# A hybrid attention block on eight cores: incoming state from hi/lo operands of single heads, an earlier third piece of x^T, and VectorE folding the first squares

## The edit

The incoming state is computed head by head. The transposed sums are stored so that hi and lo of one head lie side by side (a stationary operand of 128 columns), and hi and lo of a ring slot lie in one tensor, so that one matmul takes both as its moving operand. Each product of a k-tile, pair and side is one matmul that gives all four partial products, lo x lo included, in different quarters of a bank; VectorE and ScalarE then pick out and add the parts (`states`, `first_state_out`). The order around it changes: the state reads stand after output unit (1, 0), and VectorE and ScalarE take units and splits of the output projection in another order. At the start x^T of the first three tiles comes in three early pieces of 256 columns and a late rest of 256, where it was two pieces and a rest of 512. The folds of the first squares move from GpSimd to VectorE, between weight units. At the end the squares of the last piece are made and summed by one VectorE instruction, where ScalarE squared and VectorE scaled and added. Row constants share one semaphore.

```diff
@@ -46,7 +46,7 @@
...
-FIRST, HALVES = 2, 4
+FIRST, HALVES, FIRST_X = 2, 4, 3
...
@@ -137,8 +137,8 @@
...
-        w_hi = [alloc(f"w_hi{i}", [P, 2 * HALF], F32R) for i in range(RING)]
-        w_lo = [alloc(f"w_lo{i}", [P, 2 * HALF], F32R) for i in range(RING)]
+        w_both = [alloc(f"w_both{i}", [P, 2, 2 * HALF], F32R) for i in range(RING)]
+        w_hi, w_lo = ([v[:, i, :] for v in w_both] for i in range(2))
...
         def own_dense(pe, g, i):
 
             for t in range(OWN if g == "q" else OWN + 1):
-                pe.wait_ge(xt_lo_ready, t + 1)
+                pe.wait_ge(*((first_lo, (OWN + 1) * i + t + 1) if i < FIRST_X else (xt_lo_ready, t + 1)))
                 if g == "q":
                     ins = dense(pe, g, i, t, t)
                 else:
...
@@ -469,14 +470,14 @@
                 act.wait_ge(xt_loaded[t], 16)
             nc.scalar.activation(xt_squares[t], xt_landing(t), ACT.Square).then_inc(ss_ready, 1)
 
-        def fold(pool, t):
-
-            pool.wait_ge(ss_ready, t + 1)
+        def fold(dve, t):
+
+            dve.wait_ge(ss_ready, t + 1)
             for i, n in enumerate((HALF, 2 * P, P)):
                 if i:
-                    pool.wait_ge(folded, 3 * t + i)
+                    dve.wait_ge(folded, 3 * t + i)
                 v = xt_squares[t]
...
+                nc.vector.tensor_tensor(v[:, 0:n], v[:, 0:n], v[:, n:2 * n], ALU.add).then_inc(folded, 1)
 
...
@@ -509,7 +510,7 @@
             nc.gpsimd.tensor_tensor(rstd[:, m:m + 1], ms[:, m:m + 1], neg_half[:, 0:1], ALU.pow).then_inc(rstd_ready, 1)
 
         def split_xt_hi(act, n):
-            c = slice(HALF if n <= EDGE else 0, D)
+            c = slice(FIRST_X * 2 * P if n <= EDGE else 0, D)
...
@@ -580,7 +581,7 @@
 
             pe.wait_ge(w_lo_ready, UNIT_OF[("kg", i)] + 1)
             if i > 0:
-                pe.wait_ge(xt_lo_ready, OWN)
+                pe.wait_ge(*((first_lo, (OWN + 1) * i + OWN + OWN + 1) if i == 1 else (xt_lo_ready, OWN)))
             for t in range(OWN):
                 x_h, x_l = xt_parts(t)
                 for k in range(3 * i, min(3 * i + 3, KT)):
...
@@ -1049,14 +1050,21 @@
                 if k % 2 == 1:
                     ins.then_inc(at_ready, 1)
 
+        def at_block(i, blocks):
+
+            a = 4 * (i % 2)
+            return at_half[i // 2][:, a:a + 4, blocks, :]
+
+        def sums_of(i):
+            return bank[:, B_SUM + i, :].rearrange("p (a b n) -> p a b n", b=2, n=DK)
+
         def at_split_hi(act, i):
             act.wait_ge(at_ready, i + 1)
-            nc.scalar.activation(at_hi[:, i * HALF:(i + 1) * HALF], bank[:, B_SUM + i, :], ACT.Copy).then_inc(at_hi_ready, 1)
+            nc.scalar.activation(at_block(i, slice(0, 4, 3)), sums_of(i), ACT.Copy).then_inc(at_hi_ready, 1)
 
         def at_split_lo(dve, i):
-            c = slice(i * HALF, (i + 1) * HALF)
             dve.wait_ge(at_hi_ready, i + 1)
-            nc.vector.tensor_tensor(at_lo[:, c], bank[:, B_SUM + i, :], at_hi[:, c].bitcast(F32),
+            nc.vector.tensor_tensor(at_block(i, slice(1, 3)), sums_of(i), at_block(i, slice(0, 4, 3)).bitcast(F32),
                                     ALU.subtract).then_inc(at_lo_ready, 1)
 
         def first_state(pe, i):
...
             pe.wait_ge(at_lo_ready, i + 1)
             if i == 0:
                 pe.wait_ge(gg_out, OWN)
-            hi, lo = unit_ready(pe, "gv", i)
+            unit_ready(pe, "gv", i)
+            both = w_both[slot_of("gv", i)]
+            at = (at_hi, at_lo)[i // 2]
             for p in range(2):
                 for j in range(2):
-                    k = 2 * i + j
-                    a = slice(k * GK + p * P, k * GK + (p + 1) * P)
-                    v = slice(j * HALF + p * 2 * DV, j * HALF + (p + 1) * 2 * DV)
-                    ins = three_pass(bank[:, B_S0 + p, 0:2 * DV], at_hi[:, a], at_lo[:, a], hi[:, v], lo[:, v],
-                                     k == 0, k == KT - 1)
+                    for side in range(2):
+                        a = 4 * DK * (4 * (i % 2) + 2 * j + p) + 2 * DK * side
+                        v = j * HALF + (2 * p + side) * DV
+                        first = i == 0 and j == 0 and p == 0
+                        ins = nc.tensor.matmul(bank[:, B_S0 + side, p * 2 * DV:(p + 1) * 2 * DV], at[:, a:a + 2 * DK],
+                                               both[:, :, v:v + DV], start=first, stop=i == 3 and j == 1,
+                                               skip_group_check=True)
             ins.then_inc(unit_used, 1)
 
...
@@ -1099,40 +1111,44 @@
                                            start=True, stop=True)
             ins.then_inc(u_ready, 1)
 
+        def state_parts(side, rows, part):
+
+            v = bank[rows * DK:(rows + 1) * DK, B_S0 + side, :].rearrange("p (a b v) -> p a b v", a=2, b=2)
+            return v[:, :, part, :]
+
         def first_state_out(act):
 
             act.wait_ge(*released[("gv", 3)])
-            act.wait_ge(own_exp, 2)
-            for p in range(2):
-                for j in range(2):
-                    r, g = slice(j * DK, (j + 1) * DK), 2 * p
-                    ins = nc.scalar.activation(state[r, 0, p, :], bank[r, B_S0 + p, j * DV:(j + 1) * DV], ACT.Copy,
-                                               scale=chunk_g[r, g:g + 1])
-            ins.then_inc(s0_out, 1)
+            for side in range(2):
+                nc.scalar.activation(state[side * DK:(side + 1) * DK, 1, :, :], state_parts(side, 1 - side, 0),
+                                     ACT.Copy).then_inc(s0_out, 1)
 
         def states(dve):
 
+            dve.wait_ge(*released[("gv", 3)])
+            for side in range(2):
+                nc.vector.tensor_copy(state[side * DK:(side + 1) * DK, 0, :, :], state_parts(side, side, 1)).then_inc(state_ready, 1)
+            for side in range(2):
+                v = state[side * DK:(side + 1) * DK, 0, :, :]
+                dve.wait_ge(state_ready, side + 1)
+                nc.vector.tensor_tensor(v, state_parts(side, side, 0), v, ALU.add).then_inc(state_ready, 1)
+            dve.wait_ge(s0_out, 2)
+            dve.wait_ge(state_ready, 4)
+            nc.vector.tensor_tensor(state[:, 0, :, :], state[:, 0, :, :], state[:, 1, :, :], ALU.add).then_inc(state_ready, 1)
             dve.wait_ge(u_ready, 1)
-            dve.wait_ge(s0_out, 1)
+            dve.wait_ge(own_exp, 2)
             for c in range(CHUNKS):
                 t, i = divmod(c, 2)
-                if c > 0:
-                    dve.wait_ge(state_ready, 2 * c)
+                dve.wait_ge(state_ready, 5 + 2 * c)
                 for p in range(2):
                     update = bank[:, B_U + i, t * 2 * DV + p * DV:t * 2 * DV + (p + 1) * DV]
-                    g = t * 4 + p * 2 + i
-                    if c == 0:
-                        ins = nc.vector.tensor_tensor(state[:, c, p, :], update, state[:, c, p, :], ALU.add)
-                    else:
-                        ins = nc.vector.scalar_tensor_tensor(out=state[:, c, p, :], in0=state[:, c - 1, p, :],
-                                                             scalar=chunk_g[:, g:g + 1], in1=update, op0=ALU.mult,
-                                                             op1=ALU.add)
-                    ins.then_inc(state_ready, 1)
+                    g = p * 2 if c == 0 else t * 4 + p * 2 + i
+                    nc.vector.scalar_tensor_tensor(out=state[:, c, p, :], in0=state[:, max(c - 1, 0), p, :],
+                                                   scalar=chunk_g[:, g:g + 1], in1=update, op0=ALU.mult,
+                                                   op1=ALU.add).then_inc(state_ready, 1)
 
         def state_reads(pe, t):
-            pe.wait_ge(state_ready, 4 * t + 4)
-            if t == 0:
-                pe.wait_ge(s0_out, 1)
+            pe.wait_ge(state_ready, 5 + 4 * t + 4)
             for i in range(2):
                 c = 2 * t + i
...
+
+        def last_squares(dve):
+
+            t, c = PIECES[4]
+            dve.wait_ge(fin_added, 5)
+            dve.wait_ge(ms2_ready, 2 * OWN + 4)
+            nc.vector.tensor_tensor_reduce(out=hs[:, t, c], in0=x_own[:, t, c], in1=x_own[:, t, c], scale=1.0 / D,
+                                           scalar=ms2[:, 1, t, 1:2], op0=ALU.mult, op1=ALU.add,
+                                           accum_out=ms2[:, 1, t, 2:3]).then_inc(ss2_ready, 1)
 
         def final_mean(dve, p):
...
 
         def final_rstd(pool, t):
-            pool.wait_ge(ms2_ready, 2 * OWN + (5 if t else 2))
+            pool.wait_ge(ms2_ready, 2 * OWN + (4 if t else 2))
+            if t == 1:
+                pool.wait_ge(ss2_ready, 2 * OWN + 5)
...
                 load_half(sp, 3, 0)
                 load_half(sp, 3, 1)
                 units(N_KG + 0)
+                load_first(sp, 2, 0)
+                load_first(sp, 2, 1)
+                units(N_KG + 1)
+                load_first(sp, 2, EDGE)
+                units(N_KG + 2)
                 load_xt(sp, 0)
```

(114 more changed lines are left out.)

## The computation

```python
hn = rms_norm(h, norm1_w)                                  # h: meta tokens, then x
sq, sk, sv, gq, gk, gv, gg, glr = split(hn @ w_in)
swa_out = swa_sink_attention(sq, sk, sv, sinks, valid)      # window of 128, 8 query heads
log_a = log_sigmoid(glr @ gla_gate_w2 + gla_gate_b) / 16    # 4 heads, key dim 64, value dim 128
# gated linear attention, per head and chunk of 64 frames:
#   S_c = diag(G_c) S_(c-1) + U_c,  U_c = kdec_c^T v_c,  o = q S_c
gla_o = rms_norm(chunk_causal_gla(gq, gk, gv, log_a, valid), gla_norm_w) * silu(gg)
h = h + concat(swa_out, gla_o) @ w_out
hn2 = rms_norm(h, norm2_w)
h = h + (silu(hn2 @ w_gate) * (hn2 @ w_up)) @ w_down        # 1024 -> 2816 -> 1024
return rms_norm(h, final_norm_w)
```

## Where the time went without the edit

| what | value |
|---|---|
| measured time, median of 3 | 400.79 us (400.29 to 401.23) |
| the profiled execution | 400.21 us, span of its slowest core 398.4 us |
| TensorE busy | 388.6 us, 98% of the span |
| VectorE, ScalarE, GpSimd busy | 280.4, 238.2, 38.8 us |
| VectorE busy from 30 to 40 us | 9.93 of 10 us |
| share of the last-ending chain | TensorE 87%, DMA 3%, issue 3%, VectorE 2% |
| granted TensorE clock | 0.995 to 0.998 on every core |
| the small matmuls of `sum_squares` begin | 36.65 us |
| output projection begins, state reads begin | 182.27 us, 185.26 us |
| the last store is issued | 395.17 us |

### Its profile

One profiled execution on the slowest core, in us unless ns is written; L12 is line 12 of the kernel. 1 busy time (PEld: TensorE's weight loads), 2 busy tenths in 40 slices (PEclk: granted clock), 3 DMA queues, 4 the chain that ended last, 5 costly groups with the idle time before them and its releaser, 6 DMA issues.

```text
span 398.4 us, 6183 instructions; the slowest of 8 cores (396.1 to 398.4 us)
## 1 busy us (share of the span) xinstructions
PE 388.6 (98%) x2257; PEld 332.8 (84%) x2257; DVE 280.4 (70%) x449; ACT 238.2 (60%) x421; POOL 38.8 (10%) x54
## 2 busy tenths in 40 slices
PE   8989999999999999999999999999999999999994
PEld 4768988899899888898888888888888888888883
DVE  2779978878888856768867576666666666666644
ACT  4684499788877646757456555555555555555523
POOL 0055101223131200200200000000000000000001
PEclk9999999999999999999999999999999999999998
DMA  8984952594884065526635965555565655654002
GB/s 199 296 275 139 254 188 89 151 293 146 251 229 150 0 191 186 159 97 189 201 112 180 267 184 193 172 203 190 181 199 178 202 190 185 201 174 151 2 0 106
DMA packets 21517, 69.27 MB, mean 174 GB/s; under 512 B 2672, under 2 KB 3952, under 8 KB 21488
## 3 DMA queue, kind: packets, MB, share of 16 engines
q1 hardware_dynamic: 20752, 67.70, 54.9%
q10 hardware_dynamic: 736, 1.18, 1.2%
HBM read 67.83 MB, written 1.05 MB: 173 GB/s over the span
## 4 chain that ended last, share of the span: by engine, by line
PE 87%; DMA 3%; issue 3%; SPq 2%; DVE 2%; ACT 2%; POOL 0%; ACTq 0%
PE bank L373 19%; PE bank L374 18%; PE bank L375 18%; PE bank L1365 17%; PE bank L1370 9%; DMA stage<-in_w 3%; PE bank L770 1%; PE bank L778 1%; SPq L350 1%; SPq L530 1%; DVE w_lo L342 1%; PE bank L665 0%; PE bank L1289 0%; ACT w_hi L333 0%; PE bank L686 0%
## 5 line engine op out<-in xcount | busy, mean ns | idle before, releaser
L1365 PE MATMUL bank<-xo,w_hi 128*128 128x512 f32 x216 | 53.9, 392 | 0.1
L340 DVE TENSOR_TENSOR w_lo<-stage,w_hi 128x1024 fp32r<-128x1024 f32 x36 | 44.1, 1225 | 14.0 <-ACT w_hi L331 12.8
L373 PE MATMUL bank<-wkg_hi,xt_lo 128*128 128x272 f32 (+2 forms) x158 | 50.6, 320 | 0.0
L375 PE MATMUL bank<-wkg_hi,xt_hi 128*128 128x272 f32 (+2 forms) x158 | 49.9, 316 | 0.0
L374 PE MATMUL bank<-wkg_lo,xt_hi 128*128 128x272 f32 (+2 forms) x158 | 49.8, 315 | 0.0
L331 ACT ACTIVATE w_hi<-stage 128x1024 fp32r<-128x1024 f32 x36 | 38.0, 1057 | 17.4 <-PE bank L375 17.3
L340 DVE TENSOR_TENSOR wkg_lo<-stage,wkg_hi 128x1024 fp32r<-128x1024 f32 x26 | 32.8, 1263 | 18.6 <-ACT wkg_hi L331 18.6
L1365 PEld LDWEIGHTS bank<-xo,w_hi 128*128 128x128 f32 x216 | 39.4, 188 | 7.7 <-issue 0.3
L373 PE MATMUL bank<-w_hi,xo 128*128 128x512 f32 (+1 forms) x96 | 37.6, 392 | 2.2 <-DVE w_lo L342 1.8
L375 PE MATMUL bank<-w_hi,xo 128*128 128x512 f32 (+1 forms) x96 | 36.6, 382 | 0.0
L374 PE MATMUL bank<-w_lo,xo 128*128 128x512 f32 (+1 forms) x96 | 36.6, 381 | 0.0
(11 more groups left out here) (258 smaller groups left out, 858.4 us busy)
## 6 DMA issues: line engine op xcount, KB each, us to landing
stage<-in_w SPq DMA_DIRECT2D x70, 512.0 KB, 4.5
lead<-in_w SPq DMA_DIRECT2D x16, 512.0 KB, 4.5
xt_in<-in_xt SPq DMA_DIRECT2D x14, 512.0 KB, 5.6
stage<-in_x SPq DMA_DIRECT2D x9, 512.0 KB, 5.6
x_in<-in_x SPq DMA_DIRECT2D x6, 512.0 KB, 6.7
stage<-in_first_w SPq DMA_DIRECT2D x4, 256.0 KB, 8.7
x_own<-in_x SPq DMA_DIRECT2D x2, 512.0 KB, 6.9
stage<-in_w SPq DMA_DIRECT2D x2, 408.0 KB, 11.1
```

Of the source, the lines that this page charges most:

```text
L340: ins = nc.vector.tensor_tensor(lo, stage[STAGE_OF[n]][:, c], hi.bitcast(F32), ALU.subtract)
L373: nc.tensor.matmul(o, a_l, b_h, start=first, stop=False)
L375: return nc.tensor.matmul(o, a_h, b_h, start=False, stop=last)
L1365: nc.tensor.matmul(bank[:, b, :], hi[:, k * P:(k + 1) * P], n2[:, k, :, :].rearrange("p s n -> p (s n)"), start=k == 0, stop=False)
```

## Measured

New time over old: 0.9963, so close to no change.

Measured together with the kernel before, the changed kernel took 399.21 us (median of 7, 398.39 to 399.93) against 400.29 us (median of 7, 399.96 to 401.23). The ratio is 0.9963, interval 0.9948 to 0.9978: faster by 0.37%, which is 1.5 us (0.0037 x 400.29), with 0.9 to 2.1 us inside the interval; the two medians themselves lie 1.1 us apart, inside it too. 1.9 us had been forecast.

A forecast was written before the change was run, and what follows sets the result against it. The prediction took TensorE, busy for 98% of the span, to bound the kernel. It summed 400.8 - 1.6 (state) - 0.1 (start) - 0.2 (end) = 398.9 us, range 397.9 to 400.4.

The forecast's parts named there:

- the 16 matmuls: Incoming state on TensorE: 32 matmuls of 256 columns in place of 48, 0.12 us each, removing 1.9 us.
- The new waits behind the state: After the incoming state: VectorE has little idle time, so 0.3 us of new waits, leaving net -1.6 us.
- VectorE's copies and additions: Incoming state on VectorE: two copies and three additions ahead of the updates, some 1.6 us.
- The start: Up to the squares' matmuls: early waits turn into a wait there, net 0 to 0.3 us gained, taken as -0.1.
- the folds' cost on VectorE: Start: three folds cost VectorE 4.2 us; some 4 us come back from faster remainders without GpSimd folding.
- the way to 401.8 us: Start: VectorE stays slow without GpSimd's folds, squares' matmuls wait some 3 us longer, state reads late; chance of slower 0.05.
- The squares' matmuls: Start on TensorE: these small matmuls wait for the third fold and again begin near 36.5 to 37 us.
- A wait on the third fold: Start: the third fold stands behind the kvg remainder on VectorE, so the squares' small matmuls wait for it.
- The end: Last piece's squares: one VectorE instruction of about 0.45 us replaces 0.7 us of ScalarE square and VectorE addition, -0.2 us.

## Afterwards

### Why the prediction was right, and where it missed

The forecast was 398.9 us, 1.9 us less, in a range of 397.9 to 400.4. It came out at 399.21 us, and 1.5 us less against the kernel before in the same runs.

**The main cause is the 16 matmuls that the incoming state no longer needs.** That step was right in mechanism and size. One stationary operand of hi and lo of one head against hi and lo of the weights gives in 32 matmuls what took 48; each costs 0.12 us before and after, so 16 x 0.12 = 1.9 us. The stretch that holds them fell from 10.3 to 8.4 us. With 16 unused matmuls put back into the changed kernel it was 10.3 us again and the kernel was no longer faster than before, but 0.27% slower (interval 0.13 to 0.41%). With the new state alone put into the kernel before, start and end as they were, the stretch was 8.4 us too; what that kernel takes in total at full clock was not measured.

**The new waits behind the state were put at 0.3 us; they are 0.7 us.** The term was mis-sized, and the place was wrong. VectorE's copies and additions had been taken as 1.6 us more; it spends 4.9 us on the state in place of 2.3, 2.6 us more. The state reads and the output projection took no harm (24.2 us from the first update to the norm's transposes, before and after). But the first residual addition starts 19.4 us after the first update in place of 17.6 (core 0: 197.07 - 177.6 against 198.02 - 180.4), behind two remainders of feed-forward weights, and so TensorE finds the normed rows late: 25.9 us from the norm's transposes to the first turned unit, 25.2 before. With these two remainders moved behind the first residual, it started 17.6 us after the update again and the stretch was 25.4 us. That shows the cause of 0.5 of the 0.7 us; the rest stays open.

**The start was put at 0.1 us of gain; in the two profiles it is a loss of 0.3 us at the first weighted values, and no difference could be measured.** That the folds' cost on VectorE would roughly be paid by faster remainders was right: three folds take 3 x 1.4 = 4.2 us, and on core 1 the remainders of this stretch fell by 4.3 us (6.1 to 4.2, 5.2 to 3.6 and 2.2 to 1.4 us for its three groups; a single one of 128x512 on average from 1065 to 747 ns). With the folds put back on GpSimd in the changed kernel they took 1047 ns again. So the way to 401.8 us that had been kept open, a VectorE that stays slow, did not come. The Trainium skill, page "SBUF — State Buffer", section "Who interferes with whom", states that a VectorE instruction with two inputs in SBUF contends with a GpSimd instruction that reads SBUF. These remainders and folds are such a pair, and the trace agrees.

The step that failed is when and where TensorE would wait. The squares' matmuls had been expected near 36.5 to 37 us; they began at 34.3 to 35.4 us, 1.3 us earlier than before in the median, and TensorE's waits on weight remainders fell from 1.7 to 0.6 us (medians of the cores; the row from which 1.8 us had been read has 2.1, 1.8 and 0.3). A wait on the third fold came as forecast (on five cores, up to 0.7 us), but a second one followed that had not been seen: VectorE makes the first means some 3.8 us after TensorE has come to the squares, in place of 1.9, the scales come later, and TensorE stands 0.5 to 0.6 us for the first softmax. From the means to the first weighted values it is 25.95 to 25.98 us on every core of the changed kernel, so it is the means that set them; before it was 26.2 us and more, and what was equal on all cores was the 28.1 us from the squares. Core 2 shows it best, since TensorE came at 34.3 us in both kernels. VectorE's means, before and after:
```profile
36.13 0.16 DVE L491 TENSOR_SCALAR ms<-bank 128x3 f32<-128x3 f32 x1
```
```profile
38.15 0.15 DVE L492 TENSOR_SCALAR ms<-bank 128x3 f32<-128x3 f32 x1
```
Its first weighted values began at 62.4 us before and 64.1 after. Put alone into the kernel before, the folds on VectorE gave a ratio of 1.0003 (0.9983 to 1.0023) and the third early piece 1.0011 (0.9987 to 1.0035). The wait on the softmax came with either of them: with the folds on six of the eight cores, with the piece on the two where TensorE reached the squares first (34.1 and 34.3 us). So it is not the folds' doing alone.

**The end was put at 0.2 us; the chain shortened by 0.14 us.** From its start to the end of the read of its accumulator the VectorE instruction takes 0.48 us, in place of 0.71 for the square on ScalarE and the addition on VectorE, and 0.09 of these 0.23 us go again ahead of it and behind it. From the last addition to the end of the span it is 5.6 us in place of 6.1; the other 0.4 us lie behind GpSimd's power, in the last scaling and the store, which the change does not touch. On another chip the whole was 5.7 us with the new end and 5.9 to 6.0 us with the old one.

The sum from the traces: 1.9 - 0.7 - 0.3 + 0.5 = 1.4 us, the difference of the median spans (397.95 - 396.55) and within the measured 0.9 to 2.1 us. That the forecast of 1.9 us lay near it is in part luck: the state brought 0.4 us less than the 1.6 forecast and the start 0.4 us less than its 0.1, and the end gave back 0.3 us more than its 0.2, most of it where nothing was changed. What stays open: with the 16 matmuls put back, measured on another chip, the kernel was 1.1 us slower than before (0.5 to 1.6), of which the traces name 0.7 around the norm, less what the end saves. The median span of the cores differs by 0.9 us there (397.7 against 396.8). The rest would lie in the start, but on that chip the kernel before has no trace, and the two halves of the start measured alone are each within their noise.

### What to carry to other kernels

When a product of split operands covers several heads at once and throws the cross terms away, put hi and lo of one head side by side instead: at equal matmul cost the cross terms are replaced by the wanted partial products. Count the additions that then fall to VectorE, and look not only at the next consumer but at the next place where VectorE is last; move what is not urgent (weights for later) behind the item that TensorE will need. Taking work from GpSimd to VectorE can be nearly free in throughput where the two slow each other, and still delay a short chain that stands behind it in VectorE's order.

### What was not expected of the hardware

A copy or addition of only 64 partitions x 256 elements from PSUM cost 0.42 us, as much as an addition of 128 partitions x 256 elements from PSUM (0.42 us, L1478 at the end): four half-height instructions cost as much as four full ones, 1.76 of the 2.6 us that VectorE spends more. A matmul with hi and lo interleaved in two strided pieces of 128 columns kept the 0.12 us of a plain one of 256. On a chip that granted cores 0 to 3 a clock of 0.81 from 18 to 30 us, TensorE came to the squares at 35.7 to 37.1 us, and none of these cores waited for the first softmax, with either place of the folds: a wait that is read at one clock need not be there at another.
